# Expert-layer V sums on column tiles of TensorE, eight V buffers, two PSUM homes for the token-major copy, and a later read-out of a tile's sum

## What was changed

V's rows are gathered in another layout: in the gathers of four slots, each quarter of 32 partitions holds other slots for the tokens of one quarter, so that four stationary matrices of 128x32 do the work of four diagonals of 128x128, each into its own 32 rows of the accumulator. For that each head's weights and indices are moved between partitions by 16 small matmuls each (`move`), DVE makes the narrow diagonals of a head with one product, and V's gathers read a moved copy of the indices (`expert_q`). V_RING is 8, LAG is 24. `f_tok` has two homes; the transposes of the next tile follow head 4. ACT copies a tile's sum out behind the first steps of the next tile's first head. Turned sums have one home (a second for the last). Loops over tiles are unrolled. The tables are split: those of the first stage are loaded there, the others in the second mixer stage.

```diff
-U_RING, V_RING = 8, 4
-LAG = 20
+U_RING, V_RING = 8, 8
+QUADS = 4
+QROWS = P // QUADS
+LAG = 24
...
-            diag = psb("diag", [P, TOPK, P])
+            diag = psb("diag", [P, 2, TOPK, QROWS])
...
-            f_tok = ps[:, 0:2, :].rearrange("p a b -> p (a b)")
-            acc = ps[:, 2:4, :]
-            q_ps, s_ps = ps[:, 4, 0:2 * P], ps[:, 5, 0:2 * NK]
+            f_tok = [ps[:, 2 * b:2 * b + 2, :].rearrange("p a b -> p (a b)") for b in range(2)]
+            acc = ps[:, 4:6, :]
+            q_ps, s_ps = ps[:, 7, 0:2 * P], ps[:, 7, 2 * P:2 * P + 2 * NK]
+            moved_ps = ps[:, 6, 0:TOPK]
...
                     def gather_v(t, s):
-                        pool.wait_ge(v_added, t * SLOTS + (s + 1 + SLOTS - V_RING))
+                        at = s % 4 * 4 + s % TOPK // 4
+                        if s % TOPK == 0:
+                            pool.wait_ge(experts_moved, t * PH + s // TOPK + 1)
+                            pool.sem_inc(turn, 1)
+                        pool.wait_ge(v_added, (t + 1) * GROUPS + (s - V_RING) // 4 + 1)
...
-                                ap=expert[:, s // TOPK, s % TOPK:s % TOPK + 1], axis=0)
+                                ap=expert_q[:, s // TOPK, at:at + 1], axis=0)
...
+                    def keep_sum(t):
+                        act.wait_ge(v_added, (t + 2) * GROUPS)
+                        at = uT[:, :, tokens_of(t)]
+                        for half in range(2):
+                            last = act.activation(at[:, 4 * half:4 * half + 4, :],
+                                                  acc[:, half].rearrange("p (a b) -> p a b", a=4), ACT.Copy)
+                        last.then_inc(sum_taken, 1)
...
+                            if j < 6 or more:
+                                soften(t * PH + (j + 2), j % 2)
+                            if j == 0 and t > 0:
+                                keep_sum(t - 1)
+                            if j < 4 or more:
+                                take_q(t * PH + (j + 4))
+                                take_scores(t * PH + (j + 4), (j + 4) % PH)
...
-                                act.activation(diag[:, k], ident, ACT.Copy,
-                                               scale=weight[:, j, k:k + 1]).then_inc(diag_ready, 1)
...
+                    def keep_experts(n, h):
+                        dve.wait_ge(experts_out, n + 1)
+                        dve.tensor_copy(expert_q[:, h], moved_ps).then_inc(experts_moved, 1)
+
+                    def spread_weights(t, j):
+                        dve.wait_ge(weights_out, t * PH + j + 1)
+                        if t * PH + j >= 2:
+                            dve.wait_ge(v_added, GROUPS + (t * PH + j - 1) * TOPK // 4)
+                        full = [P, TOPK, QROWS]
+                        dve.tensor_tensor(diag[:, j % 2], moved_ps.unsqueeze(2).to_broadcast(full),
+                                          col("eye").unsqueeze(1).to_broadcast(full),
+                                          ALU.mult).then_inc(diag_ready, 1)
...
                                 if k == 1 and j > 0:
                                     weigh(t, j - 1)
+                                if k == 4 and t * PH + j > 0:
+                                    spread_weights(*divmod(t * PH + j - 1, PH))
+                                if k == 7 and t * PH + j > 0 and (j < 7 or more):
+                                    keep_experts(t * PH + j + 1, (j + 1) % PH)
...
                     def turn(n):
-                        if n >= 2:
-                            pe.wait_ge(y_added, n - 1)
+                        if 1 <= n < 2 * tiles - 1:
+                            pe.wait_ge(y_added, n)
...
                         for j in range(PH):
+                            move_weights(t, j)
+                            if j < 6 or more:
+                                move_experts(t * PH + (j + 2), t * PH + j + 1)
...
+                            for g in range(4):
...
+                                first = j * TOPK + 4 * g
...
+                                for s in range(first, first + 4):
+                                    pe.wait_ge(v_landed[s % V_RING],
+                                               t * (16 * SLOTS // V_RING) + 16 * (s // V_RING + 1))
+                                if g == 0:
+                                    pe.wait_ge(diag_ready, t * PH + (j + 1))
                                 for half in range(2):
-                                    last = pe.matmul(acc[:, half], diag[:, k], v_rows[:, r, half * 512:half * 512 + 512],
-                                                     start=(s == 0), stop=(s == SLOTS - 1))
+                                    for c in range(QUADS):
+                                        last = pe.matmul(
+                                            acc[QROWS * c:QROWS * (c + 1), half], diag[:, j % 2, 4 * c + g],
+                                            v_rows[(first + c) % V_RING][:, half * 512:half * 512 + 512],
+                                            start=(first == 0), stop=(first == SLOTS - 4))
...
+                                if g == 0 and (j < 4 or more):
...
                                     query(t * PH + (j + 4), (j + 4) % PH, t * PH + (j + 4))
...
+                            if j == 4 and more:
+                                if t > 0:
+                                    pe.wait_ge(dots_done, t * SLOTS + U_RING)
                                 by_token(t + 1)
+
+                    def move(src):
+                        for q in range(QUADS):
+                            for c in range(QUADS):
+                                last = pe.matmul(moved_ps[QROWS * q:QROWS * (q + 1), 4 * c:4 * c + 4],
+                                                 ident[:, QROWS * c:QROWS * (c + 1)], src[:, q::QUADS],
+                                                 start=True, stop=True)
+                        return last
+
+                    def move_weights(t, j):
+                        n = t * PH + j
+                        pe.wait_ge(weight_ready, n + 1)
+                        pe.wait_ge(experts_moved, min(n + 2, tiles * PH))
+                        move(weight[:, j]).then_inc(weights_out, 1)
+
+                    def move_experts(n, spread):
+                        pe.wait_ge(expert_ready, n + 1)
+                        if spread:
+                            pe.wait_ge(diag_ready, spread)
...
+                        move(expert_f[:, n % 2]).then_inc(experts_out, 1)
...
-                        sp_eng.dma_start(consts[:], consts_in).then_inc(consts_loaded, 16)
+                        sp_eng.dma_start(dft[:], dft_in).then_inc(consts_loaded, 16)
...
+                    if part == "ckv":
+                        sp_eng.dma_start(consts[:], consts_in).then_inc(consts2_loaded, 16)
```

More of the change, by code:

```diff
@@ L682, in peer @@
             u_rows = psb("u_rows", [P, U_RING, D])
-            v_rows, _ = view(weights, peer_free, V_RING, D)
-            diag = psb("diag", [P, TOPK, P])
+            v_low, _ = view(weights, peer_free, 4, D)
+            v_high = psb("v_rows", [P, V_RING - 4, D])
+            v_rows = [v_low[:, r] for r in range(4)] + [v_high[:, r] for r in range(V_RING - 4)]
+            diag = psb("diag", [P, 2, TOPK, QROWS])
             xs = psb("xs", [P, KT, P])
@@ L779, in _ @@
                         gather_u(0, s)
-                    with pool.Fori(0, tiles - 1) as t:
-                        tile(t, True)
-                    tile(tiles - 1, False)
+                    for t in range(tiles):
+                        tile(t, t < tiles - 1)
                 @block.scalar
@@ L840, in tile @@
                                                      lambda d, _: col("final_g")[:, d:d + 1], None)
-                        act.wait_ge(v_added, t * SLOTS + 2 * SLOTS)
-                        at = uT[:, :, tokens_of(t)]
-                        for half in range(2):
-                            last = act.activation(at[:, 4 * half:4 * half + 4, :],
-                                                  acc[:, half].rearrange("p (a b) -> p a b", a=4), ACT.Copy)
-                        last.then_inc(sum_taken, 1)
                     stage(0)
@@ L860, in _ @@
                                         lambda d, _: modc[:, layer, 3, d, 1:2])
-                    with act.Fori(0, tiles - 1) as t:
-                        tile(t, True)
-                    tile(tiles - 1, False)
+                    for t in range(tiles):
+                        tile(t, t < tiles - 1)
+                    keep_sum(tiles - 1)
                 @block.vector
@@ L998, in _ @@
                         norm.dve_scale(dve, norm_steps)
-                    with dve.Fori(0, tiles - 1) as t:
+                    for n in range(2):
+                        keep_experts(n, n)
+                    for t in range(tiles):
                         dve.sem_clear(own)
-                        tile(Steps(dve, own), t, True)
-                    dve.sem_clear(own)
```

(12 more changed lines are left out.)

124 lines of the change are left out of this document (60 added, 64 removed).

## What the kernel has to compute

```python
q   = token @ w_q                        # 8 heads, two halves of 128
s1, s2 = q1 @ keys1.T, q2 @ keys2.T      # 128 scores each
v1,i1 = top16(s1); v2,i2 = top16(s2)
top,pos = top16(v1[:,None] + v2[None,:]) # 16 of 256 sums
expert = i1[pos // 16] * 128 + i2[pos % 16]
g   = softmax(top)
h   = gelu(sum(token * u[expert]))       # one row of U per expert: a dot product
y  += sum(g * h * v[expert])             # one row of V per expert: a weighted sum
```

## Where the time went without the edit

| what | value |
|---|---|
| median of 3 runs | 2862.96 us (2861.06 to 2864.89) |
| the profiled execution | 2870.3 us |
| its span, first to last instruction | 2868.5 us |
| busy: PE, DVE, POOL, ACT | 2306.9, 1650.0, 1453.2, 565.5 us |
| gathers (queue q0): MB, share of 16 DMA engines | 805.40 MB, 72.5% of the span |
| mean granted clock of PE | 0.962 |

### Its profile

How to read it: one execution, slowest core, us unless ns; L and a number is a source line. 1 busy time by engine, 2 the same in 40 slices (tenths; PEclk the granted TensorE clock), 3 DMA queues, 4 the chain that set the end, 5 groups by cost and what they waited for, 6 DMA issues and landing times. The chain is left out here.

```text
span 2868.5 us, 26803 instructions
## 1 busy us (share of the span) xinstructions
PE 2306.9 (80%) x7296; PEld 1114.6 (39%) x7296; DVE 1650.0 (58%) x4025; ACT 565.5 (20%) x1497; POOL 1453.2 (51%) x1548
## 2 busy tenths in 40 slices
PE   7998848788788887887878887999865887888787
PEld 3445623333333333333333333555562333333333
DVE  3223486666666666666666652255658666666651
ACT  2561211111111111111111112134421111111112
POOL 0000066766666666667666773000016667667773
PEclk9998979999999999999999999999888999999998
DMA  8347399999999999999999997310049999999996
GB/s 361 147 179 304 120 340 382 395 379 382 359 379 392 389 375 364 381 397 383 376 397 383 400 396 274 143 59 1 27 187 354 376 388 391 384 392 377 401 408 213
DMA packets 231774, 913.22 MB, mean 318 GB/s; under 512 B 25537, under 2 KB 27713, under 8 KB 224833
## 3 DMA queue, kind: packets, MB, share of 16 engines
q0 software_dynamic: 221184, 805.40, 72.5%
q1 hardware_dynamic: 10432, 105.99, 9.2%
HBM read 910.25 MB, written 1.05 MB: 318 GB/s over the span
## 5 line engine op out<-in xcount | busy, mean ns | idle before, releaser
L1068 PE MATMUL banks<-weights,peer_diag 128*128 128x512 f32 x3072 | 1490.4, 617 | 464.1 <-DMA weights<-in_peer_v_dram,peer_expert 319.1
L962 DVE CUSTOM_DVE_ANT_0 peer_u_rows<-peer_u_rows,banks 128x1024 f32<-128x1024 f32 x768 | 937.4, 1221 | 644.2 <-DMA peer_u_rows<-in_peer_u_dram,peer_expert 590.3
L755 POOL DMA_INDIRECT peer_u_rows<-in_peer_u_dram,peer_expert x768 | 727.1, 947 | 814.6 <-issue 502.0
L1068 PEld LDWEIGHTS banks<-weights,peer_diag 128*128 128x128 f32 x3072 | 537.8, 191 | 1355.9 <-issue 892.8
L764 POOL DMA_INDIRECT weights<-in_peer_v_dram,peer_expert x768 | 721.3, 939 | 415.6 <-issue 191.9
L831 ACT ACTIVATE peer_diag<-cols,peer_weight 128x128 f32<-128x128 f32 x768 | 237.5, 388 | 11.6 <-PE banks L1068 11.0
L1022 PEld LDWEIGHTS banks<-peer_xs,weights 128*128 128x128 f32 x1536 | 182.9, 196 | 28.4 <-issue 19.1
L1022 PE MATMUL banks<-peer_xs,weights 128*128 128x128 f32 x1536 | 183.9, 279 | 9.0 <-ACT peer_xs L788 9.0
L793 ACT ACTIVATE peer_q<-banks 128x256 f32<-128x256 f32 x48 | 18.4, 384 | 680.3 <-PE banks L1022 680.3
L813 ACT ACTIVATE peer_gelu_t<-peer_gelu_t 128x16 f32<-128x16 f32 x48 | 10.4, 216 | 630.6 <-DVE peer_gelu_t L985 630.6
L601 PE MATMUL banks<-uT,weights 128*128 128x512 f32 x224 | 99.4, 602 | 4.7 <-ACT uT L156 4.7
(11 more groups left out here) (242 smaller groups left out, 1638.8 us busy)
## 6 DMA issues: line engine op xcount, KB each, us to landing
weights<-in_mod_w_dram SPq DMA_DIRECT2D x24, 2048.0 KB, 9.1
weights<-in_peer_q_dram SPq DMA_DIRECT2D x8, 2048.0 KB, 13.3
peer_u_rows<-in_peer_u_dram,peer_expert POOLq DMA_INDIRECT x768, 6.4
weights<-in_peer_v_dram,peer_expert POOLq DMA_INDIRECT x768, 6.4
weights<-in_od_dram SPq DMA_DIRECT2D x4, 2048.0 KB, 14.6
weights<-in_ev_in_dram SPq DMA_DIRECT2D x7, 1024.0 KB, 24.8
even_mixer<-in_ev_out_dram SPq DMA_DIRECT2D x1, 4096.0 KB, 14.0
weights<-in_od_out_dram SPq DMA_DIRECT2D x1, 4096.0 KB, 13.5
```

The costliest lines, as they stand in the source:

```text
L755: pool.indirect_dma_start(out=u_rows[:, s % U_RING, :], out_offset=None, in_=peer_u[layer], in_offset=bass.IndirectOffsetOnAxis(ap=expert[ ...
L962: dve.tensor_tensor_reduce(out=u_rows[:, r], in0=u_rows[:, r], in1=f_tok, scale=1.0, scalar=0.0, op0=ALU.mult, op1=ALU.add, accum_out=dot[ ...
L1068: last = pe.matmul(acc[:, half], diag[:, k], v_rows[:, r, half * 512:half * 512 + 512], start=(s == 0), stop=(s == SLOTS - 1))
```

## Timing with the edit

Run time went down by 4.3%.

The changed kernel takes 2744.1 us (median; 2740.1 to 2746.4), the kernel before beside it 2863.9. The ratio is 0.957, 95% interval 0.955 to 0.960. The forecast was 2786. The profiled execution takes 2744.5 us, span 2742.7: 125.8 less than before.

The account below looks back on a forecast made before the run. POOL's gather issue was taken as the pace, with 231 us lost over its pitch. Terms −115 −17 −7 −17 +67 +12 gave −77: 2793 us profiled, 2786 us on the median; range 2705 to 2858.

Parts of the forecast that it names:

- Slot-7 pauses: POOL's waits at the V gather of slot 7 for PE to free a V buffer, in 44 heads, vanish: −115 us.
- Tile boundaries: Two PSUM homes let transposes run earlier, removing slot-4 pauses, −23.5; transposes join the chain in four heads, +6: −17 us.
- Start: At the start of a call the pause goes, −11.5; four more U's run at DVE's pace, +4.5: −7 us.
- Tail: The last V gathers of each call alternate two groups and lose 17 us over the pitch instead of 34: −17 us.
- The new wait: U gather waits 1.45 us in 46 heads behind V landing, group, weights' move, diagonals and dot, at 1.2 GHz: +67 us.
- DVE beside POOL: POOL's issues are stretched by one more 128x512 DVE product per head, the diagonals: +12 us.
- Constants and loops: Table loads shifted between stages, 0 (bounds −4 and +4 us); unrolled loops issue the same work, 0 (bounds ±5).
- The clock holds: Rival, chance 0.14: PE stays at 2.4 GHz, so no dot wait; −144 or −156 us, 2719 to 2707.
- The move takes over: Rival, chance 0.11: PE's small matmuls take 7.1 us, wait 6.6 us in 46 heads, +305, about 3024 us.
- The column groups don't run at once: Rival, chance 0.02: a group of V sums on PE costs 6.9 us at 2.4 GHz, wait 4.0, 2903 us.
- DMA is the bound: Rival, chance 0.10: the DMA engines already limit, pauses only drain a queue; about 2860 us, no change.
- My floor of 1.242 us per gather: POOL's issue pitch in the expert stage as the least time per gather, asking for 422 GB/s; the change leaves it.

Follow-up runs that it names:

- The ring alone: The kernel before with eight V buffers instead of four and its tables split to fit, 128x128 diagonals kept: 2732.4 us, ratio 0.953.
- Fillers: Six matmuls on a zero 128x32 stationary added behind the second and third group of each head in the changed kernel: 2733.6 us, ratio 0.952.
- k = 3: The changed kernel with the diagonals built behind the fourth dot of a head instead of the fifth: 2857.1 us, ratio 0.997 to the kernel before.
- LAG 20: The changed kernel with LAG = 20 instead of 24: 2720.4 us, ratio 0.949 to the kernel before.
- LAG 22: The changed kernel with LAG = 22 instead of 24: 2723.2 us, ratio 0.952 to the kernel before.
- k = 5: The changed kernel with the diagonals built behind the sixth dot of a head instead of the fifth: 2729.9 us, ratio 0.951 to the kernel before.

## Afterwards

### Why the prediction was right or wrong

The direction, the mechanism of the gain and the new wait were forecast. The median was 42 us below the forecast, the profiled execution's gain 49 us above it (126 against 77). One step carries 45 of these; the other terms are off by +6, +9, −6 and −14, which nearly cancel, and that part is luck.

- *Slot-7 pauses, −115:* −115. The ring alone shows that this is its doing.
- *Tile boundaries, −17:* −17. The pauses at slot 4 fall by 22 (−23.5 forecast). The transposes cost 5 (+6 forecast): where they stand in the chain, POOL loses 1.74 us at slot 13 against 0.49 in the other heads, four times. That the transposes join the chain held. The pauses that come when the sum is put first show what the deferral is worth, 30 us.
- *Start, −7:* −1. The pause behind the first V's goes as forecast, −11.5, but the U's ahead cost 10 more, not 4.5: 6 at slots 22 to 24, and 4 at slot 8, where POOL waits for the first dot.
- *Tail, −17:* −8. It is a term of the sum that was mis-sized. I forecast half clock and then took the middle between both clocks. The tail's timeline:

```profile
1657.07 0.94 POOL L777 DMA_INDIRECT peer_v_rows<-in_peer_v_dram,peer_expert_q  x1 [5.13 <-PE banks L1100]
...
1671.10 0.94 POOL L777 DMA_INDIRECT peer_v_rows<-in_peer_v_dram,peer_expert_q  x1 [3.16 <-PE banks L1100]
```

Eight slots take 14.0 us (1657.07 to 1671.10) where I had 12.0 to 13.8 and took a value between: 4.1 over the pitch, six times, 25 us of the 26.5.

- *The new wait, +67:* +22, the 27.4 us of slot 13 without the 5 of the transposes. **This is the step that failed, and in it the price of the move.** Landing 6.4 (measured 6.4) and the group 3.64 (3.64) held. The move took 0.85 to 1.31 us, median 1.10 for the weights, where I took 1.9. With 1.1 the forecast's chain is 14.3 against 13.66, a wait of 0.6 us; measured are 0.49 in the heads without transposes. I had it wrong twice over. The move is cheaper at either clock: its 32 records cost 0.85 us at 2.4 GHz, not 1.2, and 1.31 at 1.2 GHz, not 1.9. And PE need not be at 1.2 GHz when it comes to them: in the windows above PE rests at 0.52, sums a group at 0.50, and the move behind it and the transposes has 1.00. Of the 48 moves of weights 17 took 0.85 to 0.89 us and 14 took 1.28 to 1.31. The lower bound of 0.5 was nearer than the rows of the turned mod rows, which load four times the columns.

The Trainium skill (TensorEngine Tiling (Array Packing), Instruction Overhead) puts some 60 cycles on every matmul. For 32 of them that is an estimate of 0.8 us at 2.4 GHz and 1.6 at 1.2. The trace agrees with the first, at 0.85, and not with the second: the moves at a granted clock of 0.50 took 1.28 to 1.31.

- *DVE beside POOL, +12:* +6, and by another product. Stretched issues lose 15.4 us in all where they lost 9.3, none of it under the diagonals; 12.7 of it stands at one place (the U gather ahead of V slot 11, in 37 heads), under the same one-hot product as before:

```profile
578.24 0.69 DVE L934 TENSOR_TENSOR peer_hot<-peer_hot,peer_ids_f 128x512 f32<-128x512 f32 x1
578.43 1.31 POOL L763 DMA_INDIRECT peer_u_rows<-in_peer_u_dram,peer_expert  x1 [0.30 <-issue]
```

- *Constants and loops, 0:* the split measures 0. The unrolled loops weren't tried alone.
- *What had no term:* the other scattered delays, −14.

The terms as measured, −115 −17 −1 −8 +22 +6 −14, are −127. The ends of the two calls' stretches (first issue, what lies between the calls, and behind the last) change by −4, +3 and +2 and leave 125.8.

Of the signs that I had named, the slot-7 pauses, the place of the new one (slot 13), the clock (0.67) and the groups (3.64) came as said. The wait of DVE ahead of the diagonals was longer (10.4 us, not 5 to 9), and POOL's pause and the moves were shorter.

**The rivals.** *The clock holds* fell: 0.67 in the stage. Fillers that gave part of the clock back were worth 10 us; an estimate of the most it could give is the 27 us of slot 13 and part of the tail. *The move takes over* was this mechanism at another price; at k = 3 it is seen at a wait of 3.1 us, where I had put its break-even, and there the gain is indeed gone (0.997). *The column groups don't run at once* fell: sixteen records take 3.64 us at half clock, the price of the earlier trace rows. *DMA is the bound* was wrong for this kernel (landing 6.4 us, 404 GB/s, pauses traced to DVE and PE), but true close behind it: when POOL's last waits are removed, the engines' 414 GB/s ends the gain, not the 422 that 1.242 us per gather would need. At that rate the 805.4 MB of gathers take 1945 us, 38 more than at POOL's pitch. My floor of 1.242 us per gather was thus too low; the 419 GB/s were seen for 55 us only. The Trainium skill (DMA: Bandwidth & Descriptors, Specifications) has about 358 GB/s of HBM for a core; by the same page's measurements (Bandwidth) that is a core's share when both cores on the memory stream, and one core alone reaches more. Here one core runs, and the runs hold 414 over 1240 us, 16% above that figure.

That the narrow diagonals at LAG 20 hold the landing below 9 us, while the 128x128 ones let it rise to 13, can be read off POOL. In the narrow kernels a V gather waits for a whole group of four, the last of which was issued ten issues, 12.4 us, earlier; 3.64 for the group and 0.3 of handoff leave 8.5 us for its landing, by this estimate. In the first call at LAG 20, LAG 22 and k = 5, the pauses of up to 1.1 us at V slots 0, 4, 8 and 12 stand, where the landing is on the trace, behind a last member that took 8.2 to 8.8 us to land (at 553.1 us of LAG 20: landed after 8.3, POOL 0.42 late), and no landing is above 8.9. So the wait pays the backlog back in small sums, slot by slot, and the 128x128 kernel, which waits for one slot only, pays at the boundary. That no other cause holds the landing down wasn't tried.

What stays open: why the landing rises in steps of about 1 us in the eight-buffer kernel (10.2 to 11.2 at 580 us, 11.7 to 12.7 at 637).

### What to carry to other kernels

Sum what the issuing engine loses over its pitch, by place in the loop; here that gave the gain to within 1 us, while busy shares said nothing. When a change combines a deeper ring with a faster way of consuming it, price the ring alone first: here it was the whole gain, and the rest cost 12 us until its order was tuned (LAG 20 is 12 us below the ring alone). A new chain between engines is worth counting in issues against its duration, as one position in the order (k = 3, 4 or 5) was worth 113 or 14 us. And a head shown as an example should be compared with the average first: the one shown here holds the transposes too, and loses three times as much as the others.

### What the runs showed of the hardware

- Behind a rest at a granted clock of 0.52, a group of V sums at 0.50 and eight transposes, the small matmuls of the move ran at 1.00.
- 32 records of 128x32 by 128x4 take 0.85 us at 2.4 GHz, 27 ns each, and 1.31 at 1.2 GHz, 41 ns each; a second such set directly behind adds 0.6 at the full clock.
- In the kernels measured, gathers of 128 rows of 4 KB run at 414 GB/s at most over a millisecond, at a DMA share of 1.02; POOL issues one per 1.242 us, which asks for 422 GB/s. Where POOL is not held between two tile boundaries, the landing grows by some 5 us in 330 us.
- Halving a gather's rows to 2 KB left POOL's issue at 1.24 us and brought the landing to 5 us.
